# A fused two-layer-stack kernel: the four HGRN heads computed two at a time

### What does this kernel compute?

```python
def _hgrn2(q, f_logit, i, lb):
    ...
    def step(state, inp):
        qc, kc, ic, gc = inp
        G = jnp.cumsum(gc, axis=2)
        diff = G[:, :, :, None, :] - G[:, :, None, :, :]
        decay = jnp.exp(jnp.where(tri[:, :, None], diff, -jnp.inf))
        attn = jnp.einsum('bhtd,bhsd,bhtsd->bhts', qc, kc, decay)
        o = attn @ ic + jnp.einsum('bhtd,bhdv->bhtv', qc * jnp.exp(G), state)
        g_last = G[:, :, -1:, :]
        state = (jnp.exp(g_last[:, :, 0, :, None]) * state
                 + jnp.einsum('bhsd,bhsv->bhdv', kc * jnp.exp(g_last - G), ic))
        return state, o
    s0 = jnp.zeros((b, HGRN_HEADS, HGRN_DIM, HGRN_DIM), f32)
    _, o = lax.scan(step, s0, (chunks(q.astype(f32)), chunks(kk), chunks(i.astype(f32)), chunks(log_f)))
```

### Which lines change?

The four heads are handled as two pairs (`g`), and a stage is done for both heads of a pair in one interlude. The stages stand behind the units H, H+1, H+5, H+6 and H+10 (H = 48) in place of twelve units in a row; behind H+5 stage 2 of the first pair and stage 0 of the second follow each other. The state chain on VectorE alternates between the two heads of a pair, and each step waits for the step of its own head. The second head has its own scores and states in space that the attention used before; VectorE clears that second score tile once. ScalarE takes both heads out of PSUM with one copy in place of two. The taps of the convolution move to the units H+2, H+3, H+7 and H+8. The number of products, of state steps and of squares is the same.

```diff
@@ -199,6 +199,8 @@
         Lb = c3(att[:, 0:1024], a=2)
         Pb = c3(att[:, 1024:2048], a=2)
 
+        hA = [c3(v, a=TT) for v in (hA0, att[:, 1024:1280])]
+        hS2 = [hS, c3(att[:, 0:1024], a=8)]
         turned = gate.rearrange("p a b -> p (a b)")[:, 1024:2048]
         PTb = c3(turned, a=2)
         khT = c3(hz.rearrange("p a b -> p (a b)"), a=TT)
@@ -334,7 +336,9 @@
         Y_SLOT = (0, 0, 1, 1)
         Y_DONE = (0, 6, 8, 10)
         A_FROM, E_FROM, H_FROM = 26, 34, 48
-        CONV_AT = (H_FROM + 2, H_FROM + 5, H_FROM + 8, H_FROM + 11)
+        CONV_AT = (H_FROM + 2, H_FROM + 3, H_FROM + 7, H_FROM + 8)
+        steps_h = {H_FROM: ((0, 0),), H_FROM + 1: ((1, 0),), H_FROM + 5: ((2, 0), (0, 1)), H_FROM + 6: ((1, 1),),
+                   H_FROM + 10: ((2, 1),)}
         steps_a = {A_FROM + 3 * n // 2: n for n in range(8)}
         steps_a[A_FROM - 1] = -1
         steps_ab = {(14 + n, 1): [(1, n)] for n in range(-1, 8)}
@@ -655,47 +659,56 @@
             def dsa_v(h, kt):
                 return kvw[:, kt, P + 64 * (h // 4):P + 64 * (h // 4) + 64]
 
-            def hgrn(hd, stage):
+            def hgrn(stage, g):
                 if stage == 0:
                     pe.wait_ge(sem("hg_f"), 1)
-                    for t in range(TT):
-                        c = slice(t * P, (t + 1) * P)
-                        m = pe.matmul(ps[:, W0, c], c3(hW, a=4)[:, hd, c], c3(hF, a=4)[:, hd, c],
-                                      start=True, stop=True)
+                    for i in range(2):
+                        for t in range(TT):
+                            c = slice(t * P, (t + 1) * P)
+                            m = pe.matmul(ps[:, W0, (2 * i + t) * P:(2 * i + t + 1) * P], c3(hW, a=4)[:, 2 * g + i, c],
+                                          c3(hF, a=4)[:, 2 * g + i, c], start=True, stop=True)
                     m.then_inc(sem("hg_a"), 1)
                     for t in range(TT):
-                        c = slice(t * P, (t + 1) * P)
-                        m = tr(ps[:, W1, c], c3(hX, a=4)[:, hd, c])
+                        for i in range(2):
+                            m = tr(ps[:, W1, (2 * t + i) * P:(2 * t + i + 1) * P],
+                                   c3(hX, a=4)[:, 2 * g + i, t * P:(t + 1) * P])
                     m.then_inc(sem("hg_kt"), 1)
                 elif stage == 1:
-                    if hd == 0:
+                    if g == 0:
                         pe.wait_ge(sem("evac"), evac_no["hi"] + 1)
-                    pe.wait_ge(sem("hg_ktc"), hd + 1)
-
-                    pe.wait_ge(sem("hg_am"), hd + 1)
-                    if hd >= 1:
-
-                        pe.wait_ge(sem("hg_oc"), hd)
-                    for n in range(NHB - 1):
-                        t, b = divmod(n, P // HB)
-                        r = slice(b * HB, (b + 1) * HB)
-                        m = pe.matmul(ps[:, W0 + b, S + t * P:S + (t + 1) * P], khT[r, t, hd * P:(hd + 1) * P],
-                                      hin[r, t, hd * P:(hd + 1) * P], start=True, stop=True)
+                    pe.wait_ge(sem("hg_ktc"), g + 1)
+
+                    pe.wait_ge(sem("hg_am"), g + 1)
+                    if g >= 1:
+
+                        pe.wait_ge(sem("hg_oc"), g)
+                    for i in range(2):
+                        c = slice((2 * g + i) * P, (2 * g + i + 1) * P)
+                        for n in range(NHB - 1):
+                            t, b = divmod(n, P // HB)
+                            r = slice(b * HB, (b + 1) * HB)
+                            m = pe.matmul(ps[:, W0 + b, (2 * i + t) * P:(2 * i + t + 1) * P], khT[r, t, c], hin[r, t, c],
+                                          start=True, stop=True)
                     m.then_inc(sem("hg_u"), 1)
                 else:
-                    pe.wait_ge(sem("hg_s"), 7 * hd + 4)
                     for t in range(TT):
-                        o = ps[:, W3, t * P:(t + 1) * P]
-                        m = pe.matmul(o, hA[:, t, :], hin[:, t, hd * P:(hd + 1) * P], start=True, stop=True)
-                        for b in range(P // HB):
-                            n = t * (P // HB) + b
-                            if n == 0:
-                                continue
-
-                            pe.wait_ge(sem("hg_s"), 7 * hd + n)
-                            m = pe.matmul(ps[b * HB:(b + 1) * HB, W3, t * P:(t + 1) * P],
-                                          c3(hE, a=4)[:, hd, n * HB:(n + 1) * HB], hS[:, n, :],
-                                          start=False, stop=True, skip_group_check=True)
+                        for i in range(2):
+                            hd = 2 * g + i
+                            if (t, i) == (0, 0):
+
+                                pe.wait_ge(sem("hg_s"), 14 * g + 8)
+                            c = (2 * t + i) * P
+                            m = pe.matmul(ps[:, W3, c:c + P], hA[i][:, t, :], hin[:, t, hd * P:(hd + 1) * P], start=True,
+                                          stop=True)
+                            for b in range(P // HB):
+                                n = t * (P // HB) + b
+                                if n == 0:
+                                    continue
+
+                                pe.wait_ge(sem("hg_s"), 14 * g + 2 * (n - 1) + i + 1)
+                                m = pe.matmul(ps[b * HB:(b + 1) * HB, W3, c:c + P],
+                                              c3(hE, a=4)[:, hd, n * HB:(n + 1) * HB], hS2[i][:, n, :],
+                                              start=False, stop=True, skip_group_check=True)
                     m.then_inc(sem("hg_o"), 1)
 
             seq = []
@@ -749,11 +762,11 @@
 
                         pe.wait_ge(sem("qk_T"), 1)
                     att_step(0, steps_a[u], dsa_q, dsa_k, dsa_v)
-                if H_FROM <= u < H_FROM + 12:
-                    if u == H_FROM + 1:
-
-                        pe.wait_ge(sem("y_lo"), 2)
-                    hgrn((u - H_FROM) // 3, (u - H_FROM) % 3)
+                if u == H_FROM + 1:
+
+                    pe.wait_ge(sem("y_lo"), 2)
+                for stage, g in steps_h.get(u, ()):
+                    hgrn(stage, g)
                 if u == H_FROM + 17:
 
                     pe.wait_ge(sem("hg_y"), 1)
@@ -1295,21 +1308,17 @@
                 if u == E_FROM + 9:
                     act.activation(hE, hE, ACT.Exp, scale=-1.0)
                     act.activation(hX, hX, ACT.Exp, scale=-1.0).then_inc(sem("hg_e2"), 1)
-                if H_FROM <= u < H_FROM + 12:
-                    hd, stage = divmod(u - H_FROM, 3)
+                for stage, g in steps_h.get(u, ()):
                     if stage == 0:
-                        act.wait_ge(sem("hg_kt"), hd + 1)
-                        act.activation(khT[:, :, hd * P:(hd + 1) * P],
-                                       ps[:, W1, 0:S].rearrange("p (a b) -> p a b", a=TT),
-                                       ACT.Copy).then_inc(sem("hg_ktc"), 1)
+                        act.wait_ge(sem("hg_kt"), g + 1)
+                        act.activation(khT[:, :, g * S:(g + 1) * S], c3(ps[:, W1, :], a=TT), ACT.Copy).then_inc(sem("hg_ktc"), 1)
                     if stage == 2:
-                        act.wait_ge(sem("hg_o"), hd + 1)
-                        act.activation(o_all[:, :, hd * P:(hd + 1) * P],
-                                       ps[:, W3, 0:S].rearrange("p (a b) -> p a b", a=TT),
-                                       ACT.Copy)
-                        for t in range(TT):
-                            m = act.activation(up_t[:, t, 0:P], ps[:, W3, t * P:(t + 1) * P], ACT.Square,
-                                               accum_out=st20[:, 4 * t + hd:4 * t + hd + 1])
+                        act.wait_ge(sem("hg_o"), g + 1)
+                        act.activation(o_all[:, :, g * S:(g + 1) * S], c3(ps[:, W3, :], a=TT), ACT.Copy)
+                        for i in range(2):
+                            for t in range(TT):
+                                m = act.activation(up_t[:, t, i * P:(i + 1) * P], ps[:, W3, (2 * t + i) * P:(2 * t + i + 1) * P],
+                                                   ACT.Square, accum_out=st20[:, 4 * t + 2 * g + i:4 * t + 2 * g + i + 1])
                         m.then_inc(sem("hg_oc"), 1)
                 if u == H_FROM + 12:
                     link(act.activation(hE, hgt.rearrange("p a b -> p (a b)"), ACT.Exp, scale=-1.0))
@@ -1829,6 +1838,10 @@
                                       imask[:, P:3 * P].unsqueeze(1).to_broadcast([P, 8, S]),
                                       ALU.add).then_inc(sem("bm_ok"), 1)
                     dve.wait_ge(sem("bm_ok"), 1)
+                if u == H_FROM - 4:
+
+                    dve.wait_ge(sem("att_tr"), STEPS)
+                    link(dve.memset(hA[1], 0.0))
                 if u == H_FROM:
                     dve.wait_ge(sem("evac"), evac_no["cb"] + 1)
                 if u in CONV_AT:
@@ -1864,32 +1877,38 @@
```

(44 more changed lines are left out.)

### What did one profiled run look like?

One profiled execution on the slowest core, in us unless ns is written; L12 is line 12 of the kernel. 1 busy time (PEld: TensorE's weight loads), 2 busy tenths in 40 slices (PEclk: granted clock), 3 DMA queues, 4 the chain that ended last, 5 costly groups with the idle time before them and its releaser, 6 DMA issues.

```text
span 1042.0 us, 16589 instructions
## 1 busy us (share of the span) xinstructions
PE 1032.9 (99%) x5978; PEld 886.7 (85%) x5978; DVE 717.0 (69%) x1138; ACT 577.4 (55%) x863; POOL 1.0 (0%) x8
## 2 busy tenths in 40 slices
PE   9999999999999999999999999999999999999997
PEld 7999887788888888898878888888998878888886
DVE  6897569777766655678676856665678668556664
ACT  5655675673645444464565544444568657444541
POOL 0000000000000000000000000000000000000000
PEclk9999999999999999999999999999999999999999
DMA  8855445455566557546324756556354336665541
GB/s 287 286 179 179 142 142 188 137 182 195 171 204 198 190 192 231 173 155 229 131 93 141 243 192 192 186 187 196 122 198 162 123 122 202 204 205 197 182 141 41
DMA packets 53656, 185.34 MB, mean 178 GB/s; under 512 B 5968, under 2 KB 9184, under 8 KB 53600
## 3 DMA queue, kind: packets, MB, share of 16 engines
q1 hardware_dynamic: 52544, 183.51, 53.5%
q10 hardware_dynamic: 1056, 1.06, 0.4%
HBM read 183.48 MB, written 1.07 MB: 177 GB/s over the span
## 4 chain that ended last, share of the span: by engine, by line
PE 97%; DVE 1%; ACT 1%; issue 0%; DMA 0%; DVEq 0%; ACTq 0%
PE ps L421 21%; PE ps L423 20%; PE ps L422 20%; PE ps L815 15%; PE ps L818 8%; PE ps L513 3%; PE ps L592 2%; PE ps L790 2%; PE ps L616 1%; PE ps L793 1%; PE ps L498 1%; PE ps L497 1%; PE ps L496 1%; PE ps L1039 0%; PE ps L997 0%
## 5 line engine op out<-in xcount | busy, mean ns | idle before, releaser
L1560 DVE TENSOR_TENSOR wlo<-raw,whi 128x1024 fp32r<-128x1024 f32 x339 | 411.6, 1222 | 161.8 <-ACT whi L1111 158.4
L1111 ACT ACTIVATE whi<-raw 128x1024 fp32r<-128x1024 f32 x339 | 354.3, 1057 | 178.8 <-PE ps L423 123.9
L421 PE MATMUL ps<-whi,y_hi 128*128 128x512 f32 (+1 forms) x524 | 206.2, 394 | 0.0
L422 PE MATMUL ps<-wlo,y_hi 128*128 128x512 f32 (+1 forms) x524 | 203.6, 389 | 0.0
L423 PE MATMUL ps<-whi,y_lo 128*128 128x512 f32 (+1 forms) x524 | 203.5, 388 | 0.0
L815 PE MATMUL ps<-hT,whi 128*128 128x512 f32 x696 | 173.8, 392 | 0.0
L815 PEld LDWEIGHTS ps<-hT,whi 128*128 128x128 f32 x696 | 126.3, 189 | 23.4
L423 PEld LDWEIGHTS ps<-whi,y_lo 128*128 128x128 f32 x524 | 98.4, 188 | 20.6
L421 PEld LDWEIGHTS ps<-whi,y_hi 128*128 128x128 f32 x524 | 98.5, 188 | 19.3 <-issue 0.5
L422 PEld LDWEIGHTS ps<-wlo,y_hi 128*128 128x128 f32 x524 | 98.6, 188 | 18.5
L818 PEld LDWEIGHTS ps<-hT,wlo 128*128 128x128 f32 x696 | 94.9, 190 | 6.8
(11 more groups left out here) (254 smaller groups left out, 1060.2 us busy)
## 6 DMA issues: line engine op xcount, KB each, us to landing
raw<-stream SPq DMA_DIRECT2D x339, 512.0 KB, 3.5
x<-x_in SPq DMA_DIRECT2D x2, 512.0 KB, 3.7
arena<-scratch ACTq DMA_DIRECT2D x1, 1024.0 KB, 11.8
arena<-rb SPq DMA_DIRECT2D x1, 1024.0 KB, 6.3
bm<-decay SPq DMA_DIRECT2D x1, 1024.0 KB, 6.0
out<-arena SPq DMA_DIRECT2D x4, 256.0 KB, 2.1
cst<-const SPq DMA_DIRECT2D x1, 906.0 KB, 9.0
arena<-gfin SPq DMA_DIRECT2D x1, 512.0 KB, 4.7
```

What stands on the lines that cost most here:

```text
L421: pe.matmul(o, a[0], b[0], start=start, stop=False)
L422: pe.matmul(o, a[0], b[1], start=False, stop=False)
L1111: act.activation(whi[:, u % RING, :], raw[:, u % RAW, :], ACT.Copy).then_inc(sem("hi_done"), 1)
L1560: dve.tensor_tensor(wlo[:, u % RING, :], raw[:, u % RAW, :], whi[:, u % RING, :].bitcast(F32), ALU.subtract).then_inc(sem("lo_done"), 1)
```

### What were the times without the change?

| | |
|---|---|
| median time of the kernel before | 1044.2 us |
| the profiled execution's own time | 1043.76 us |
| its span in the trace | 1042.0 us |
| PE busy | 1032.9 us (99%) |
| DVE busy | 717.0 us (69%) |
| ACT busy | 577.4 us (55%) |
| HBM traffic | 177 GB/s over the span |
| granted TensorE clock | 0.999 of full speed |

### What did the forecast say?

TensorE was taken as the bound; 0.7 us from stage 1, 0.5 us from five other interludes and 0.4 us of waits made 1.6 us off 1044.2, so 1042.6 us, range 1041.4 to 1043.9.

### Did it help?

About level: a run takes 0.16% less time than it did.

The changed kernel takes 1042.51 us (median of 17 runs, 1042.1 to 1042.88) against 1044.2 us before (17 runs): a ratio of 0.9984, 95% interval 0.9978 to 0.9991, so 0.9 to 2.3 us less.

What follows compares the result with a forecast made beforehand.

Steps and rivals of the forecast that it cites:

- TensorE bounds the kernel here, so only the cost of interludes besides their products, and waits, can be saved: TensorE, where the change acts: 97% of the chain that ended last is its work, and its product count stays.
- A stage 1 interlude saved is worth 0.35 us: TensorE around stage 1: 0.09 us going in, 0.11 out, another 0.15 after the small products; two saved, 0.7 us.
- Every other boundary saved is worth 0.11 us, five of them 0.5 us: TensorE leaving stages 0 and 2: only the way out counted, 0.11 us each; five interludes fewer, 0.5 us.
- The two waits of the fourth head go, 0.4 us, as a stage now has four units before it needs VectorE's states: TensorE at the fourth head: waits of 0.27 and 0.30 us should go, counted as 0.4 us.
- The state chain is off the path: VectorE's chain through two heads: TensorE waited for it once, 0.30 us; hiding its latency gives the end almost none.
- The other side, a pile-up on ScalarE behind unit H+5: Stage 1 of the second pair waits for ScalarE, costing TensorE 3 us: 1045.8 us; slower by over 0.2%, chance 0.05.

### Why was the prediction right, and which terms were mis-sized?

The prediction was 1042.6 us against 1042.51 us measured, but its sum was nearer than its terms. Stage 1 was put 0.15 us too low and the waits 0.09 us too low, the other boundaries 0.29 us too high. That these misses cancel to 0.05 us is luck.

**The main cause.** (Stage 0 of a head makes scores and keys, stage 1 the state updates, stage 2 the output; each is put between two units of weight products.) The changed kernel is faster because stage 1, whose seven state updates per head are matrix products over 32 rows, pays a fixed 0.43 us each time TensorE goes from the weight products into it and back, and the change does this twice in place of four times. With stage 1 alone taken apart again the stretch grew by 0.85 us; between two kernels whose stage 1 products run over the full 128 rows, joint and apart, the difference was only 0.12 us. So stage 1 gave 0.85 us; the rest is 0.49 us of waits and 0.21 us for the other five boundaries, together 1.55 us.

**"TensorE bounds the kernel here, so only the cost of interludes besides their products, and waits, can be saved": right.** The number of products stayed at 5978, the stretch of TensorE's work that holds all HGRN interludes fell from 53.93 to 52.38 us, and what was gained there was kept to the end.

**"A stage 1 interlude saved is worth 0.35 us": mechanism right, size too small.** It was read as 0.09 us in, 0.11 us out and 0.15 us of lost pitch (0.20 less 0.035 is 0.17); it was 0.43 us. A stage 1 for two heads costs 1.32 us and one for a single head 0.87 us, so a head's fourteen recorded products add 0.45 us and the rest, 0.43 us, is fixed. Two prices at different amounts of work give that; the gaps at the edges of one interlude show only 0.37 us of it. The rest is inside: the products of stage 1 start in groups of three or four, the second group 0.21 us behind the first and later ones 0.11 us behind one another, and the weight products that follow are 0.02 us late over their unit.

**"Every other boundary saved is worth 0.11 us, five of them 0.5 us": this step failed.** They gave 0.21 us in the traces. With three of them put back the stretch grew by 0.58 us, of which 0.45 us was a wait that came with it, so 0.13 us for the three. The longer first weight product behind an interlude was taken for a price of leaving it. At stage 0 it is that in the records only: tiles there have the full form, each load starts with the product before its own as in any row of products, and a boundary costs 0.01 us. At stage 2 the delay is real, but joining two heads saved only 0.08 us, and joining stages 2 and 0 only 0.04 us. This stage alternates between full tiles and tiles 32 columns wide, and the load that follows the narrow ones starts with its own product, inside the interlude as at its end. The loads of the kernel before:

```profile
180.26 0.30 PEld L689 LDWEIGHTS ps<-arena 128*128 128x128 f32 x2 [0.20 <-issue]
180.68 0.16 PEld L696 LDWEIGHTS ps<-arena 128*32 128x32 f32 x8
181.03 0.19 PEld L421 LDWEIGHTS ps<-whi,hT 128*128 128x128 f32 x1 [0.20 <-issue]
```

The same 0.20 us of idle time stands before the full load in the middle of the stage and before the weight load behind it. Joined heads go from narrow tiles to the next head's full ones where they went to the weight products before, so the number of such changes stays. No run changed the form of stage 2, so this reading of it rests on the rows and on the 0.04 to 0.08 us per boundary.

**"The two waits of the fourth head go, 0.4 us, as a stage now has four units before it needs VectorE's states": they went, 0.49 us, but the reason fits only one.** Taking them away alone, in the kernel before with its heads one by one, gave 0.49 us. The first came from ScalarE, which had a gate's evacuation in front of the head's keys; the second from VectorE, whose chain stood behind the remainder of a unit that ScalarE had rounded late. Their idle times, 0.27 and 0.30 us, are not their prices: the first cost 0.35 us and the second 0.13 us. Four units of time help the second, for the states. The first was for keys, which in the pairs too are needed one unit later; it went because the evacuation of that place was over at 181.38 us (the first row of the next block), before TensorE had finished the keys: the last of their four products started at 182.19 us.

**"The state chain is off the path": right.** Taken through one head after the other it lasted 5.10 us in place of 3.59 us, and the stretch stayed at 52.38 us. There are four units of time, 11 us, between stage 1 and the stage that reads the states.

**The other side, a pile-up on ScalarE behind unit H+5, did not come.** There, at unit 53, a gate's evacuation, both heads' output and the next pair's keys meet. ScalarE's work, after the change:

```profile
180.32 1.06 ACT L1274 ACTIVATE arena<-arena 128x1024 f32<-128x1024 f32 x1
181.29 0.58 ACT L1317 ACTIVATE arena<-ps 128x512 f32<-128x512 f32 x1
...
182.77 0.62 ACT L1314 ACTIVATE arena<-ps 128x512 f32<-128x512 f32 x1
```

The copy of both heads out of PSUM began at 181.29 us, the keys were out at 183.39 us, and TensorE wanted them at 185.14 us, 1.75 us later.

The Trainium skill, "TensorEngine Tiling (Array Packing)", section "Key Properties", has a rule that names this: changing the tiling mode, and not merely the tile, drains TensorE. The traces agree as far as they reach: a stage 1 interlude, with one change to 32-row tiles and one back, has a fixed price of 0.43 us, and with full tiles at the same place of 0.06 us. That it is a drain, and not another delay of the load, no run here shows apart.

### What carries over to other kernels?

Where TensorE is the bound and small work is put between its products, count the changes of tile form and not the interludes: here a trip to 32-row tiles and back cost a fixed 0.43 us beside its products, with 14 of them as with 28, a trip to full tiles 0.01 to 0.06 us. What a change to tiles 32 columns wide costs, no run here isolates. Put work of one form together and leave the rest where its data is ready; the other five boundaries saved here gave 0.21 us together. Look first for waits that an order on another engine makes, since here moving two pieces of work brought a third of the gain (0.49 of 1.55 us) without any pairs; and size a fixed price from two amounts of work in the same place, not from the gaps at the edge of one.

### What was not expected of the hardware?

The 32-row form is both cheap and dear. Its products follow one another at (1.17 - 0.27) / 27 = 0.033 us (the group's duration less one product's of 0.27 us, over 27 distances), where the same number over 128 rows goes at (3.29 - 0.27) / 27 = 0.11 us. So with its fixed 0.43 us a head's stage 1 cost 0.87 us where full tiles cost 1.62 us, and the joint one 1.32 us where full tiles cost 3.18 us: the form paid for its own change even with one head, and more with two. The Trainium skill, "TensorEngine Tiling (Array Packing)", section "Key Properties", says that different tiles can load and multiply in parallel. The trace agrees as far as it shows the starts: three or four of the 32-row products start within 0.02 us of one another, where products over 128 rows start singly, 0.11 us apart.

The first weight product behind an interlude is recorded longer (0.48 to 0.50 us in place of 0.39 us) also where the boundary costs next to nothing. The price of a boundary is in the distance over a whole unit, not in that record.
